# The first x tile in four quarters from ScalarE's DMA queue, in an encoder layer on eight cores

## The diff under test

The two halves of x tile 0 leave SyncE's queue. ScalarE issues the same tile as four transfers of two chunks each (256 KB), as the first instructions of its program, each with a semaphore of its own. The split waits for a quarter before every second chunk. Since tile 0 no longer counts on the semaphore of its buffer, the later waits on that semaphore count one load less. The squares of tile 0 need no wait of their own, as they stand behind the whole split on ScalarE.

```diff
-        l_half, s_mask = m.sem("x_half"), m.sem("masks_made")
+        l_part, s_mask = [m.sem(f"x_part{u}") for u in range(4)], m.sem("masks_made")
...
-                    if n == 0:
-
-                        sp.dma_start(xr[0][:, 0:KD // 2, :], t["x_ctx"][0][:, 0:KD // 2, :]).then_inc(l_half, 16)
-                        sp.dma_start(xr[0][:, KD // 2:, :], t["x_ctx"][0][:, KD // 2:, :]).then_inc(l_x[0], 16)
-                        return
...
                 load_w(0)
                 sp.dma_start(gain[:], t["g_pre"]).then_inc(l_g, 16)
-                load_x(0)
                 load_w(1)
                 load_x(1)
...
                 def squares(n):
-                    act.wait_ge(l_x[n % NX], 16 * (n // NX + 1))
+                    if n > 0:
+                        act.wait_ge(l_x[n % NX], 16 * ((n - 1) // NX + 1 if n % NX == 0 else n // NX + 1))
...
                 def x_high(n):
                     b, u, cols = sub_at(n)
                     if n > 0:
-                        act.wait_ge(l_x[n % NX], 16 * (n // NX + 1))
+                        act.wait_ge(l_x[n % NX], 16 * ((n - 1) // NX + 1 if n % NX == 0 else n // NX + 1))
                     if b >= 2:
                         act.wait_ge(s_tile, TILE_AT["va", b - 2, BLK // P - 1] + 1)
-                    if n == 0:
-                        act.wait_ge(l_half, 16)
                     for k in range(KD):
-                        if n == 0 and k == KD // 2:
-                            act.wait_ge(l_x[0], 16)
+                        if n == 0 and k % 2 == 0:
+                            act.wait_ge(l_part[k // 2], 16)
                         nc.scalar.activation(xh[u][:, k, cols], xr[n % NX][:, k, 0:SUBS[n][1]], ACT.Copy, scale=gain[:, k:k + 1]).then_inc(s_xh, 1)
...
+                for part in range(4):
+                    act.dma_start(xr[0][:, 2 * part:2 * part + 2, :], t["x_ctx"][0][:, 2 * part:2 * part + 2, :]).then_inc(l_part[part], 16)
                 w_high(0)
                 act.wait_ge(l_g, 16)
                 x_high(0)
```

## The program it belongs to

```python
def project_in(h, w_in, b_forget):
    z = h @ w_in                      # h = rmsnorm(x, norm_mix_pre); w_in: 1024 x 3080
    ...
    qa, ka, va, fa, qb, kb, vb = jnp.split(z, splits, axis=-1)
...
def trunk_layer(x, fox_fn, band_fn, norm_mix_pre, w_in, ...):
    h = rmsnorm(x, norm_mix_pre)
    qa, ka, va, logf, qb, kb, vb = project_in(h, w_in, b_forget)
    oa = fox_fn(qa, ka, va, logf)
    ob = band_fn(qb, kb, vb)
    ...
    x = x + rmsnorm(mix, norm_mix_post)
    ...                               # SwiGLU(rmsnorm(x)), added to x
```

## Where the time went without the edit

| | before |
|---|---|
| median of 3 runs (lowest to highest) | 757.79 us (757.49 to 758.36) |
| the profiled execution's own time | 756.6 us |
| span of its slowest core (all cores) | 754.9 us (743.4 to 754.9) |
| busy over the span: TensorE / VectorE / ScalarE | 676.3 / 379.3 / 312.4 us |
| 0 to 11 us: TensorE busy / DMA | 0.00 us / 205 GB/s |
| 11 to 16 us: TensorE busy / DMA | 4.84 us / 357 GB/s |
| 100 to 170 us: TensorE busy / DMA | 69.73 us / 98 GB/s |

### Profiler output for the unedited kernel

How to read it: one execution, slowest core, us unless ns; L and a number is a source line. 1 busy time by engine, 2 the same in 40 slices (tenths; PEclk the granted TensorE clock), 3 DMA queues, 4 the chain that set the end, 5 groups by cost and what they waited for, 6 DMA issues and landing times. The chain is left out here.

```text
span 754.9 us, 14189 instructions; the slowest of 8 cores (743.4 to 754.9 us)
## 1 busy us (share of the span) xinstructions
PE 676.3 (90%) x5897; PEld 624.9 (83%) x5897; DVE 379.3 (50%) x772; ACT 312.4 (41%) x532; POOL 25.3 (3%) x50
## 2 busy tenths in 40 slices
PE   4999999999999989966889887669799999999993
PEld 3999898999999988645667765569699999999993
DVE  3590543512126235164867565466767556656323
ACT  5453225111123111245567664576454444444410
POOL 1100000000000000010011000010000000000000
PEclk9999999999999999987899998879799999999997
DMA  9711433412227314488297561466226555546201
GB/s 266 238 71 56 140 69 115 141 65 71 71 75 226 106 50 116 149 231 253 65 230 160 163 192 50 139 228 223 72 97 223 206 184 170 210 154 230 77 2 59
DMA packets 48280, 106.42 MB, mean 141 GB/s; under 512 B 9680, under 2 KB 27872, under 8 KB 41792
## 3 DMA queue, kind: packets, MB, share of 16 engines
q1 hardware_dynamic: 48216, 105.51, 45.0%
HBM read 90.95 MB, written 14.54 MB: 140 GB/s over the span
## 5 line engine op out<-in xcount | busy, mean ns | idle before, releaser
L76 PE MATMUL frt_pp<-frt_xh,kept_split 128*128 128x264 f32 (+3 forms) x352 | 109.3, 311 | 11.6 <-DVE frt_xl L651 11.2
L78 PE MATMUL frt_pp<-frt_xh,frt_wk_lo 128*128 128x264 f32 (+3 forms) x352 | 108.3, 308 | 0.0
L77 PE MATMUL frt_pp<-frt_xl,kept_split 128*128 128x264 f32 (+3 forms) x352 | 107.7, 306 | 0.0
L1847 PE MATMUL tail_pg<-tail_hh,tail_wh 128*128 128x272 f32 x352 | 103.1, 293 | 2.3 <-DVE tail_hl L2026 2.3
L1848 PE MATMUL tail_pg<-tail_hl,tail_wh 128*128 128x272 f32 x352 | 102.4, 291 | 0.0
L1849 PE MATMUL tail_pg<-tail_hh,tail_wl 128*128 128x272 f32 x352 | 102.3, 290 | 0.0
L76 PE MATMUL frt_pp<-frt_wv_hi,frt_xh 128*128 128x260 f32 (+3 forms) x328 | 99.6, 304 | 1.9 <-DVE frt_wv_lo L657 1.9
L77 PE MATMUL frt_pp<-frt_wv_lo,frt_xh 128*128 128x260 f32 (+3 forms) x328 | 98.9, 301 | 0.0
L78 PE MATMUL frt_pp<-frt_wv_hi,frt_xl 128*128 128x260 f32 (+3 forms) x328 | 98.8, 301 | 0.0
L76 PEld LDWEIGHTS frt_pp<-frt_xh,kept_split 128*128 128x128 f32 x352 | 67.3, 191 | 14.7 <-issue 11.1
L643 DVE SCALAR_TENSOR_TENSOR kept_more<-frt_pp,frt_rrow 128x512 f32<-128x512 f32 (+3 forms) x32 | 19.1, 598 | 101.9 <-PE frt_pp L78 101.6
(11 more groups left out here) (229 smaller groups left out, 1312.7 us busy)
## 6 DMA issues: line engine op xcount, KB each, us to landing
kept_rows<-in_w_gu SPq DMA_DIRECT2D x15, 1024.0 KB, 5.3
kept_raw<-in_w_slab SPq DMA_DIRECT2D x24, 512.0 KB, 4.8
kept_rows<-mid_neg_c SPq DMA_DIRECT2D x8, 1024.0 KB, 11.5
kept_rows<-in_x_ctx SPq DMA_DIRECT2D x7, 1024.0 KB, 9.5
kept_raw<-in_w_gu SPq DMA_DIRECT2D x7, 1024.0 KB, 5.0
kept_rows<-in_w_dn SPq DMA_DIRECT2D x5, 1408.0 KB, 7.3
kept_raw<-in_w_dn SPq DMA_DIRECT2D x3, 1408.0 KB, 6.8
out_va<-kept_more SPq DMA_DIRECT2D x16, 256.0 KB, 2.1
```

The lines of the kernel that those rows point to most:

```text
L76: nc.tensor.matmul(out, a_hi(k), b_hi(k), start=(k == 0), stop=False, skip_group_check=True)
L77: nc.tensor.matmul(out, a_hi(k), b_lo(k), start=False, stop=False, skip_group_check=True)
L78: last = nc.tensor.matmul(out, a_lo(k), b_hi(k), start=False, stop=(k == kk - 1), skip_group_check=True)
L1847: nc.tensor.matmul(out, h_w[:, a, k, :], hh[:, k, :], start=(k == 0), stop=False, skip_group_check=True)
```

## On the chip

The edit cost 0.74% of the run time.

| | before | after |
|---|---|---|
| median of 4 runs (lowest to highest) | 758.08 us (757.49 to 759.45) | 763.67 us (762.17 to 765.89) |
| ratio of times, 95% interval | | 1.0074 (1.0045 to 1.0102) |
| the profiled execution's own time | 756.6 us | 762.17 us |
| span of its slowest core | 754.9 us (core 3) | 760.4 us (core 7) |

The kernel became slower by 0.7%, some 5.6 us, outside the forecast range.

The account below looks back on a forecast made before the run. The prediction took TensorE to bound the front, held up at the head by the first x tile and the transfer rate. A start 2.4 us earlier, between 1.3 and 4 us, gave 755.4 us, range 753.4 to 757.6 us.

Parts of the forecast that it names:

- 2.4 us of gain: At the head: first matmul earlier by 2.4 us, taken between 4 us (slab 0 undelayed) and 1.3 us (queues sharing evenly).
- second case, even sharing by bytes: At the head: queues share evenly, slab 0 lands near 7.0 us, TensorE starts near 9.9 us, 1.3 us gained.
- an earlier start should move everything behind it by about the same amount: After TensorE's first product: its 11.2 us wait is the only long one in 200 us, so later work moves equally.
- The rival named for slower: Slab 0, starved by x's four transfers, lands near 10 us; TensorE starts about 1 us later, 758.8 us; slower: 0.08.
- TensorE does bound the front: Front of the kernel: TensorE is the limit, and at the head it waits for the first x tile until 11.16 us.

## Afterwards

### Why the prediction was wrong

**The main cause.** The change puts the first x tile on a second DMA queue, where later loads that nobody needs yet run beside it. The last quarter of the tile landed at 16.59 us (mean of eight cores) instead of 10.55 us for the last half before, and TensorE, which already had the first chunks, stood still for 3.29 us inside its first product. With those later loads held back until the tile had landed, and nothing else altered, the last quarter landed at 9.88 us, the stall was gone, and the time was 1.0003 (0.9981 to 1.0024) of before instead of 1.0074 (1.0045 to 1.0102).

**How the two queues shared.** By the packet times the two queues were taken in turn, mostly row beside row and not byte beside byte. Of the 1024 rows of the last quarter, on all eight cores, 982 had a packet of the other queue that started 3 or 4 ns before their end, and one had such a packet of its own queue alone. The first four transfers of either queue have 128 rows each, in packets of 2048 bytes (quarters), 4096 (slabs), 32 (gain) and 8192 (tile 1), and the transfers of equal rank landed 0.3 to 1.0 us apart: the fourth quarter, 256 KB, with the fourth transfer of the other queue, 1 MB of the second x tile (16.59 and 15.88 us). On one queue the quarters were ahead of that tile (11.33 against 16.15 us). Sent as one transfer from the same queue the tile landed at 9.35 us, as two at 11.37 us, as four at 16.59 us. With a useless 4 KB load put in front of the 1 MB, the last quarter landed at 13.92 us and the kernel took 758.95 us, against 765.47 us for the change without it on the same chip. On five of the eight cores the last quarter still trailed the 4 KB load by 1.7 to 4.4 us. On four of these five the four issues on ScalarE took over 2.7 us, on the other three cores 2.1 us or less; but on the fifth they took 1.86 us, so this stays unexplained.

**The step that failed: the sum ended at the first chunk.** The prediction worked out when slab 0, the first quarter and the first matmul would come, and took 2.4 us of gain from that. It never asked when the last quarter would land. Its second case, even sharing by bytes, came near the truth for the start: slab 0 near 7.0 us and TensorE near 9.9 us, against 7.38 and 10.29 us. That was partly luck, since slab 0 landed with the first quarter (7.68 us) and not, as in that case, with the second (9.07 us). But the start before was 10.04 us on the mean core; the profiled 11.16 us was the latest of eight (9.34 to 11.16). So the start gained nothing, and the end of the first product, which the sum left out, moved from 14.94 to 19.37 us.

**The second step that failed: "an earlier start should move everything behind it by about the same amount".** With the four quarters issued in the old place on the old queue, TensorE started 1.47 us earlier (8.57 us), and its first product ended at 14.95 us, as before (14.94 us); the kernel's time did not change (1.0004, 0.9983 to 1.0025). Splitting the tile moved the start but not the rest of the tile: its last part landed at 11.33 us, against 10.55 us before, and on the mean core 0.90 us of the head start went into stalls. That the landings set the end of the product on every core is not shown, as on four of the eight cores the stall was under 0.1 us. But the hoped-for gain of 2.4 us was not there even without the loss.

**The rival named for slower** was slab 0 starved until about 10 us. It was later, 7.38 against 4.69 us, but before the change the first half of x had landed only at 8.70 us, so TensorE's start moved by just 0.25 us; the loss came from the other end of the tile.

**Where the 5.6 us are.** Mean core: first matmul 0.25 us later, stalls 3.29 us, and the first value product begins 5.87 us later (43.49 to 49.36 us). Of the remaining 2.3 us, an estimate from the distances between matmul starts puts 1.6 us down to matmuls that followed each other more slowly (6.2 a core started 0.38 to 0.46 us before the next one, against 0.4 before the change); the rest belongs to the stalls, as a matmul's record lasts 0.41 us where the next starts after 0.21 us, and so covers the beginning of an idle stretch. The first six matmuls in a row that started less than 0.15 us apart began at 16.39 us before and at 24.50 us after. Of the kernel before, core 3, two matmul starts are 0.21 us apart at 15.6 us and 0.12 us at 20.6 us for the same shape. On three of the eight cores the granted clock, 1.00 until 14 us, also fell after TensorE had stood idle (to 0.53, 0.50 and 0.66 from 17 to 22 us on cores 2, 4 and 6; on the other five it stayed at 1.00). These are stretches of core 4, before and then after: length, then busy time (count) of TensorE, its weight loads, VectorE, ScalarE, GpSimd, then granted clock, DMA share, GB/s.

```profile
14.00:17.00 3.00, 3.00 (x15) 2.70 (x15) 1.57 (x3) 3.00 (x7) 0.00 (x0) 1.00 1.04 351
17.00:22.00 5.00, 5.00 (x39) 4.82 (x38) 4.38 (x13) 5.00 (x7) 1.55 (x1) 1.00 0.98 320
```
```profile
14.00:17.00 3.00, 0.00 (x0) 0.00 (x0) 0.19 (x1) 0.73 (x2) 0.00 (x0) 0.82 0.90 292
17.00:22.00 5.00, 4.62 (x13) 3.79 (x14) 2.74 (x6) 5.00 (x9) 0.00 (x0) 0.50 0.77 264
```

After the change TensorE does nothing from 14 to 17 us, and from 17 to 22 us it has a granted clock of 0.50 and starts 13 matmuls where it had started 39. The granted clock alone does not explain the pace: with the change run once more, core 4 kept 1.00 in the same stretch and started 17. Behind that everything is shifted: from 100 to 170 us TensorE is busy 69.73 us in both traces.

**What held.** TensorE does bound the front, and time lost at the head came out at the end: 5.87 us at the first value product, 5.6 us in the median.

### What to carry to other kernels

When a tile is moved to a second DMA queue, list the transfers of both queues by rank and ask what each part is paired with; here, with 128 rows in each, a load cut into one, two or four parts ended 0.3, 1.8 and 0.7 us behind the first, second or fourth transfer of the other queue. Work out the landing of the last part, not of the first, since a consumer that starts on the first part may only move its wait inside the product, where TensorE here also came to its quicker pace later (24.50 instead of 16.39 us). On one queue the order of issue held: tile 0 landed at 10.55 us and tile 1 at 15.54 us in the kernel before. If a second queue is used, hold back what is not needed yet or keep the urgent load in few transfers. Here both only took the loss away; no kernel was faster than before.

### What was not expected of the hardware

First, a useless 4 KB load, added to the other queue, made the kernel faster, 1.0015 instead of 1.0070; it has 128 rows, as many as the 1 MB load behind it. Second, the same four issues took ScalarE 1.85 us on one core of the change and 3.20 us on another, though nothing stood ahead of them in its program. ScalarE lost nothing by it, as slab 0 was awaited until 7.50 us on the slowest core. Whether a late fourth issue makes the last quarter later is not shown: on the four cores with 2.58 us or more that quarter landed at 17.56 to 18.43 us, on the others at 14.24 to 16.25 us, but with the change run once more the two groups overlapped.

With the second queue x was issued 0.9 us earlier (at 0.81 instead of 1.73 us), and nothing else was won. The price was 0.7%, with the order lost.
